# Neighbouring 1 MB weight blocks fetched by one 2 MB load in a decoder-layer kernel

## The chip, the cores and the metric

The kernel runs on the 8 cores of one Trainium2 chip. Every core computes 64 of the 512 tokens (and two halo tokens for the convolution) and reads all weights from memory for itself; nothing is exchanged between the cores. The metric is the time of the slowest core in microseconds. The median of three timed runs before the change is 977.56 us (977.18 to 981.63).

In the profile, PE is TensorE (matrix products), DVE is VectorE, ACT is ScalarE, POOL is GpSimd and SP is SyncE, which here only issues transfers. L544 is line 544 of the kernel before.

## The reference

One decoder layer in float32 with D = 2048 and 512 tokens:

```python
mod = silu(c) @ w_ada + b_ada                  # 2048 x 12288, six vectors
u = x * (1 + sc1) + sh1
y = token_mixer(u, ...)                        # in-projection, GLA heads, dilated attention, out-projection
x = layer_norm(ALPHA * x + (1 + g1) * y)
u = x * (1 + sc2) + sh2
y = conv_ffn(u, ...)                           # up 2048 x 11264, conv of width 3, silu gate, down 5632 x 2048
x = layer_norm(ALPHA * x + (1 + g2) * y)
```

What matters here is that each weight is used once: 96 blocks of `w_ada` (each 128 columns of the transposed matrix, 1 MB) and 197 blocks of the projections and the feed-forward matrices, some 293 MB per core.

## The kernel before, in words

**The plan.** `make_plan` writes the order of all work by hand as one list, `PLAN`, of steps. ACT, DVE and PE each walk through the same list and carry out their part of each step. `("ada", i)` is a dot product of a 1 MB block with silu(c): one DVE instruction on 128x2048 (L858). `("prep", h)` splits half a weight block, 128x1024, into a high and a low part: ACT copies it to a rounded format (L593), then DVE subtracts that from the raw half (L850). `("mm", h)` is the matrix products with that half. Around these lie the steps of attention, GLA, norms and convolution, many of them on DVE and ACT.

**The stream.** `stream_blocks` reads off the plan in which order the blocks are first needed; `RING_BLOCKS` is that order, without the small `x` tiles. SP issues the loads in this order (L530 to L548), one DMA of 1 MB for each block, 128 rows of 8 KB, one row per partition. The first eight projection blocks are smaller (912 KB, rows of 7296 bytes). The last block is fetched in two halves.

**The ring.** A block lands in one slot. Up to `FFN_BLOCK` (block 161 of 293), there are `RING = 5` slots, used in turn: block n in slot n % 5. From then on `MORE = 3` slots are added in memory that the first part has given back, and the order of slots is 1, 2, 3, 4, 0, 5, 6, 7, over and over. Before SP issues a load, it waits until DVE has finished the block that was in that slot (L539). Three stages can be told apart by the clock: up to about 216 us, 28 `ada` blocks and then a mix, with the eight small projection blocks every fifth; from 216 us to about 552 us blocks of both kinds and most of the attention work, still with five slots; from 552 us the feed-forward part with eight slots.

```python
                n = BLOCK_AT[item]
                if BEFORE[n] is not None:
                    sp.wait_ge(*freed(RING_BLOCKS[BEFORE[n]]))
                elif SLOTS[n] >= RING:
                    sp.wait_ge(S["y_step"], 8)
                source, size = block_source(item)
```

`block_ready` gives the semaphore and count on which ACT or DVE wait for a block: one semaphore for each slot, 16 for each load.

Of the kernel before, what the change touches and what calls it, by code (L numbers as in the profile page):

```python
# [23 lines left out]
F32 = mybir.dt.float32  # L24
# [5 lines left out]
P = 128  # L30
D = 2048
T = 512
KT = D // P
# [16 lines left out]
FIRST_W = (GH + FIRST_HEADS) * P + RANK  # L50
SLOT = 2048
HALF = SLOT // 2
RING = 5
MORE = 3
# [249 lines left out]
RING_BLOCKS = [b for b in BLOCKS if b[0] != "x"]  # L304
BLOCK_AT = {b: n for n, b in enumerate(RING_BLOCKS)}
FFN_BLOCK = BLOCK_AT["w", FIRST_HALF["ua", 0] // 2]

def ring_slots():

    late = [(FFN_BLOCK + i) % RING for i in range(RING)] + list(range(RING, RING + MORE))
    slots, before, count, last, seen = [], [], [], {}, {}
    for n in range(len(RING_BLOCKS)):
        s = n % RING if n < FFN_BLOCK else late[(n - FFN_BLOCK) % (RING + MORE)]
        slots.append(s)
        before.append(last.get(s))
        seen[s] = seen.get(s, 0) + 1
        count.append(seen[s])
        last[s] = n
    return slots, before, count  # L320

SLOTS, BEFORE, SLOT_COUNT = ring_slots()

def split_slots():

    start = FIRST_HALF["ua", 0]
    late = [(start + i) % W_RING for i in range(W_RING)] + list(range(W_RING, W_RING + W_MORE))
    slots = [h % W_RING if h < start else late[(h - start) % len(late)] for h in range(len(HALVES))]  # L330
    last, before = {}, []
    for h, s in enumerate(slots):
        before.append(last.get(s))
        last[s] = h
    return slots, before

W_SLOTS, W_BEFORE = split_slots()
ADA_ORDER = [i for step, i in PLAN if step == "ada"]
ADA_RANK = {i: r for r, i in enumerate(ADA_ORDER)}  # L340

def build(nc, x_t, x_nat, c_in, pos_rows, w_first, w_stream, w_ada_t, w_gate, vec, tok_rows, span_win,
          win_mask, band_bias, eye, folds, ln_sel, ln_rows, gnorm_rows, out):
    used = [nc.sbuf_base + 31 - (nc.sbuf_base + 31) % 32]

    def sb(name, shape, dt, at=None):
        size = int(np.prod(shape[1:])) * 4
        if at is None:
            at = used[0]  # L350
            used[0] += (size + 31) // 32 * 32
        assert at + size <= nc.sbuf_usable_end, (name, at + size - nc.sbuf_usable_end)
        return nc.alloc_sbuf_tensor_at(name, shape, dt, offset=at)

    ring = [sb(f"ring{s}", [P, SLOT], F32) for s in range(RING)]
    wH = [sb(f"wH{s}", [P, HALF], F32R) for s in range(W_RING)]
    wL = [sb(f"wL{s}", [P, HALF], F32R) for s in range(W_RING)]
    csil = sb("csil", [P, D], F32)
# [15 lines left out]
    def over(name, shape, dt, kb):  # L374

        return sb(name, shape, dt, at=base + int(kb * 1024) // 32 * 32)
# [92 lines left out]
    ring += [over(f"more{s}", [P, SLOT], F32, 8 * s) for s in range(MORE)]  # L469

    def bank(b, rows=P, cols=T):
        return ps[0:rows, b, 0:cols]

    def block_source(item):
        what, i = item
        if what == "ada":
            return w_ada_t[i], SLOT
        if i < KT // 2:
            return w_first[i], 2 * FIRST_W
        return w_stream[i - KT // 2], SLOT  # L480

    def freed(item):

        what, i = item
        if what == "ada":
            return S["ada_dot"], ADA_RANK[i] + 1
        return low_ready(2 * i + 1)

    def low_ready(h):
        return S["w_lo"], h + 1  # L490

    def block_ready(item):
        n = BLOCK_AT[item]
        return landed[SLOTS[n]], 16 * SLOT_COUNT[n]

    def raw_half(h):

        slot = ring[SLOTS[BLOCK_AT["w", h // 2]]]
        size = FIRST_W if HALVES[h][0] == "first" else HALF
        return slot[:, h % 2 * size:(h % 2 + 1) * size], size  # L500
# [22 lines left out]
    with nc.Block() as block:  # L523

        @block.sync
        def _(sp):

            sp.dma_start(c_row[0:1, :], c_in).then_inc(S["c_in"], 16)
            sp.dma_start(vecs[:], vec).then_inc(S["const_in"], 16)
            for item in BLOCKS:  # L530
                if item[0] == "x":
                    k = item[1]
                    if k >= X_RING:
                        sp.wait_ge(S["uf_ready"], k - X_RING + 1)
                    sp.dma_start(xk[:, k % X_RING, :], x_t[:, k, :]).then_inc(x_in[k % X_RING], 16)
                    continue
                n = BLOCK_AT[item]
                if BEFORE[n] is not None:
                    sp.wait_ge(*freed(RING_BLOCKS[BEFORE[n]]))  # L539
                elif SLOTS[n] >= RING:  # L540
                    sp.wait_ge(S["y_step"], 8)
                source, size = block_source(item)
                if n < len(RING_BLOCKS) - 1:
                    sp.dma_start(ring[SLOTS[n]][:, 0:size], source).then_inc(landed[SLOTS[n]], 16)  # L544
                else:

                    sp.dma_start(ring[SLOTS[n]][:, 0:HALF], source[:, 0:HALF]).then_inc(landed[SLOTS[n]], 16)
                    sp.dma_start(ring[SLOTS[n]][:, HALF:SLOT], source[:, HALF:SLOT]).then_inc(S["last_in"], 16)  # L548
# [21 lines left out]
        def _(act):  # L570
# [254 lines left out]
        def _(dve):  # L825
            V = nc.vector
# [18 lines left out]
            for step, i in PLAN:  # L845
                if step == "prep":
                    raw, size = raw_half(i)
# [4 lines left out]
                elif step == "ada":  # L852

                    slot = ring[SLOTS[BLOCK_AT["ada", i]]]
                    if ADA_RANK[i] == 0:
                        dve.wait_ge(S["silu_c"], 1)
                    dve.wait_ge(*block_ready(("ada", i)))
                    V.tensor_tensor_reduce(out=slot[:], in0=slot[:], in1=csil[:], scale=1.0, scalar=0.0,  # L858
                                           op0=ALU.mult, op1=ALU.add, accum_out=mod[:, i:i + 1])\
                        .then_inc(S["ada_dot"], 1)  # L860
                    if i == GATE1 + KT - 1:
# [25 lines left out]
                elif step == "u":  # L887
# [10 lines left out]
                    if k >= 2:  # L898
                        dve.wait_ge(S["ul_ready"], k - 1)
                    V.scalar_tensor_tensor(out=tmp4[:, k % 2, :], in0=xs, scalar=mod[:, SCALE1 + k:SCALE1 + k + 1],  # L900
                                           in1=xs, op0=ALU.mult, op1=ALU.add).then_inc(S["uf_ready"], 1)
                elif step == "ulow":
# [3 lines left out]
                                           scalar=mod[:, SHIFT1 + k:SHIFT1 + k + 1],  # L906
                                           in1=uH[:, k, :].bitcast(F32), op0=ALU.add, op1=ALU.subtract)\
                        .then_inc(S["ul_ready"], 1)
                elif step == "angles":

                    ang, turns = tmp4[:, 2, :], tmp4[:, 3, :]
# [23 lines left out]
                elif step == "la":  # L935
# [3 lines left out]
                                           in0=ps[:, 0:4, :].rearrange("p b t -> p (b t)"), scalar=0.0,  # L939
                                           in1=tmp4[:].rearrange("p b t -> p (b t)"), op0=ALU.min, op1=ALU.subtract)\  # L940
# [81 lines left out]
                elif step == "z":  # L1022

                    if i < KT:
# [3 lines left out]
                                               in1=zt[:, i % 3, :], op0=ALU.mult, op1=ALU.add)\  # L1028
# [58 lines left out]
                elif step == "final":  # L1087
# [13 lines left out]
                                           in1=lstat[:, 1, 5:6], op0=ALU.mult, op1=ALU.add).then_inc(S["both_ready"], 1)  # L1101
                    for c in range(2):
# [3 lines left out]
                                               in1=ln2r[:, 0, cols], op0=ALU.subtract, op1=ALU.mult).then_inc(S["scaled_ready"], 1)  # L1106
# [18 lines left out]
                elif step == "taps":  # L1125
# [4 lines left out]
                    for f in range(4):  # L1130
                        v = V_CONV + 4 * (FT * side + 4 * j + f)
                        V.scalar_tensor_tensor(out=y[:, f, :], in0=ps[:, HT_BANK[side], f * Q + 1:f * Q + 1 + OWN],
                                               scalar=vecs[:, v + 1:v + 2], in1=y[:, f, :], op0=ALU.mult, op1=ALU.add)\
                            .then_inc(S["tap_step"], 1)
                    for f in range(4):
# [3 lines left out]
                                               scalar=vecs[:, v:v + 1], in1=y[:, f, :], op0=ALU.mult, op1=ALU.add)\  # L1139
# [457 lines left out]
```

## Time and profile before

| | |
|---|---|
| timed runs, median of 3 | 977.56 us (977.18 to 981.63) |
| profiled execution, slowest core | span 964.0 us (cores: 958.9 to 964.0) |
| median less span | 13.6 us outside the span |
| PE busy / DVE busy / ACT busy | 837.7 / 846.9 / 578.0 us |
| DMA | 317.88 MB, mean 330 GB/s |
| ring loads | 140 + 96 + 48 of 1024 KB, 8 of 912 KB, 2 of 512 KB |

The span goes from the first to the last instruction of the slowest core. The profiled execution has no timed duration of its own beside the span; the 13.6 us are the difference between the span and the median of the timed runs, and are taken as lying outside it.
### The profile page before, as it was taken

How to read it: one execution, taken by the hardware profiler on the slowest of the kernel's cores; microseconds unless marked ns; L12 is line 12 of the kernel's file. 1: busy time of each engine (PE TensorE's matmuls, PEld its weight loads, DVE VectorE, ACT ScalarE, POOL GpSimd, SP SyncE). 2: the span in 40 equal slices, each digit the busy share in tenths (PEclk: the TensorE clock that was granted, in tenths of full speed). 3: DMA queues.
4: the chain of work that ended last, by engine and by line, in shares of the span. 5: the costliest groups of instructions: out<-in, count | busy, mean ns of one | idle time of the engine just before them, and what ended most of it. 6: DMA issues, size and time to landing. Idle time of an engine off the chain costs nothing.

```text
span 964.0 us, 10749 instructions; the slowest of 8 cores (958.9 to 964.0 us)
## 1 busy us (share of the span) xinstructions
PE 837.7 (87%) x3834; PEld 550.7 (57%) x3834; DVE 846.9 (88%) x1086; ACT 578.0 (60%) x828; POOL 11.3 (1%) x7
## 2 busy tenths in 40 slices
PE   2767868997898889979999799998987999989986
PEld 1545546784465467968875456554544555545553
DVE  7887888789999999988889889987989988878987
ACT  1311213545444554747676599786776877978873
POOL 0000000000000000000000000000004000000000
PEclk9998999998999999999999889999998999999998
DMA  8999999998999999999999999999999999999993
GB/s 274 329 332 328 343 339 342 341 336 293 335 343 346 318 343 332 330 343 342 329 335 343 344 325 338 344 336 324 346 349 331 339 348 346 330 348 345 341 335 127
DMA packets 46777, 317.88 MB, mean 330 GB/s; under 512 B 5283, under 2 KB 5605, under 8 KB 9856
## 3 DMA queue, kind: packets, MB, share of 16 engines
q1 hardware_dynamic: 45074, 311.32, 95.0%
q10 hardware_dynamic: 1651, 5.89, 2.1%
q8 instruction: 30, 0.49, 0.2%
q14 instruction: 22, 0.18, 0.1%
HBM read 316.40 MB, written 0.52 MB: 329 GB/s over the span
## 4 chain that ended last, share of the span: by engine, by line
DMA 45%; DVE 35%; PE 11%; ACT 5%; issue 4%; DVEq 0%; SPq 0%; ACTq 0%
DMA ring<-w_stream 19%; DMA more<-w_stream 15%; DVE wL L850 14%; PE ps L1155 11%; DMA ring<-w_ada_t 9%; DVE ring L858 8%; DVE wLmore L850 4%; ACT wH L593 3%; DMA ring<-w_first 1%; DVE zL L1034 1%; ACT u2f L795 1%; DVE kA L953 1%; DVE wsum L1000 0%; DMA vecs<-vec 0%; DVE tmp L949 0%
## 5 line engine op out<-in xcount | busy, mean ns | idle before, releaser
L850 DVE TENSOR_TENSOR wL<-ring,wH 128x1024 fp32r<-128x1024 f32 (+1 forms) x230 | 268.3, 1210 | 53.7 <-ACT wH L593 53.2
L593 ACT ACTIVATE wH<-ring 128x1024 fp32r<-128x1024 f32 (+1 forms) x230 | 230.7, 1044 | 110.2 <-DMA ring<-w_stream 98.0
L858 DVE CUSTOM_DVE_ANT_0 ring<-ring,csil 128x2048 f32<-128x2048 f32 x96 | 218.4, 2285 | 15.0 <-DMA ring<-w_ada_t 14.7
L1155 PE MATMUL ps<-uH,wH 128*128 128x512 f32 x208 | 89.1, 429 | 49.4 <-DVE uL L905 29.3
L850 DVE TENSOR_TENSOR wLmore<-ring,wHmore 128x1024 fp32r<-128x1024 f32 x68 | 85.2, 1299 | 7.9 <-ACT wHmore L593 7.7
L1155 PE MATMUL ps<-uL,wH 128*128 128x512 f32 x208 | 87.3, 420 | 0.0
L1155 PE MATMUL ps<-uH,wL 128*128 128x512 f32 x208 | 87.3, 420 | 0.0
L850 DVE TENSOR_TENSOR wLmore<-more,wHmore 128x1024 fp32r<-128x1024 f32 x64 | 75.1, 1217 | 6.7 <-ACT wHmore L593 6.7
L1155 PEld LDWEIGHTS ps<-uH,wH 128*128 128x128 f32 x208 | 41.0, 197 | 68.5 <-issue 35.0
L596 ACT ACTIVATE uH<-tmp,mod 128x512 fp32r<-128x512 f32 x16 | 11.6, 723 | 112.9 <-DVE tmp L900 112.9
L593 ACT ACTIVATE wHmore<-ring 128x1024 fp32r<-128x1024 f32 x68 | 68.5, 1058 | 15.3 <-DMA ring<-w_stream 14.2
L1155 PE MATMUL ps<-wHmore,u2H 128*66 128x512 f32 x176 | 72.1, 410 | 5.3 <-DVE wLmore L850 5.3
L1155 PE MATMUL ps<-wHmore,u2L 128*66 128x512 f32 x176 | 71.6, 407 | 0.0
L593 ACT ACTIVATE wHmore<-more 128x1024 fp32r<-128x1024 f32 x64 | 64.0, 1051 | 12.2 <-DMA more<-w_stream 12.0
L1155 PE MATMUL ps<-wH,u2H 128*66 128x512 f32 x176 | 70.0, 398 | 1.3 <-DVE wL L850 1.3
L1155 PE MATMUL ps<-wLmore,u2H 128*66 128x512 f32 x176 | 71.1, 404 | 0.0
L1155 PE MATMUL ps<-wH,u2L 128*66 128x512 f32 x176 | 70.4, 400 | 0.0
L1155 PE MATMUL ps<-wL,u2H 128*66 128x512 f32 x176 | 70.1, 398 | 0.0
L1155 PE MATMUL ps<-PT,xn 128*128 128x264 f32 x256 | 62.6, 393 | 0.3 <-ACT zt L707 0.3
L1155 PEld LDWEIGHTS ps<-PT,xn 128*128 128x128 f32 x256 | 48.1, 194 | 9.4 <-issue 1.6
L1155 PE MATMUL ps<-wH,zH 128*66 128x128 f32 (+1 forms) x192 | 47.1, 270 | 5.8 <-DVE wL L850 4.8
L1155 PEld LDWEIGHTS ps<-uH,wL 128*128 128x128 f32 x208 | 41.2, 198 | 11.3
(218 smaller groups left out, 1481.2 us busy)
## 6 DMA issues: line engine op xcount, KB each, us to landing
ring<-w_stream SPq DMA_DIRECT2D x140, 1024.0 KB, 15.8
ring<-w_ada_t SPq DMA_DIRECT2D x96, 1024.0 KB, 12.4
more<-w_stream SPq DMA_DIRECT2D x48, 1024.0 KB, 20.7
ring<-w_first SPq DMA_DIRECT2D x8, 912.0 KB, 13.6
xk<-x_t SPq DMA_DIRECT2D x16, 256.0 KB, 14.1
xn<-x_nat ACTq DMA_DIRECT2D x4, 1024.0 KB, 11.5
ring<-w_stream SPq DMA_DIRECT2D x2, 512.0 KB, 19.7
out<-outf SPq DMA_DIRECT2D x2, 256.0 KB, 2.1
```

What stands on the lines that cost most here:

```text
L593: A_(split_half(i)[0][:, 0:size], raw, ACT.Copy).then_inc(S["w_hi"], 1)
L596: A_(uH[:, i, :], tmp4[:, i % 2, :], ACT.Identity, bias=mod[:, SHIFT1 + i:SHIFT1 + i + 1])\
L795: A_(u2f[:, k, :], ps[:, UT_BANK[c % 2], f * Q:(f + 1) * Q], ACT.Identity, scale=lnA[:, 0, k:k + 1], bias=lnA[:, 1, k:k + 1]).then_inc(S[" ...
L850: V.tensor_tensor(lo[:, 0:size], raw, hi[:, 0:size].bitcast(F32), ALU.subtract)\
L858: V.tensor_tensor_reduce(out=slot[:], in0=slot[:], in1=csil[:], scale=1.0, scalar=0.0, op0=ALU.mult, op1=ALU.add, accum_out=mod[:, i:i + 1])\
L953: V.tensor_tensor(kA[:, i, :], t1, t2, ALU.add).then_inc(S["rot_step"], 1)
L1034: V.tensor_tensor(zL[:, k, :], zt[:, (i - 1) % 3, :], zH[:, k, :].bitcast(F32), ALU.subtract)\
L1155: return nc.tensor.matmul(out_, lhsT, rhs, start=first, stop=last, skip_group_check=True)
```

## The change

Two blocks that follow each other in the stream and lie in neighbouring slots are fetched by one load of 2 MB, 128 rows of 16 KB. For that the slots 0 to 4 become one tensor and 5 to 7 another, at the same addresses as before, and all streamed weights lie in one array, in the order of the loads; in a pair's part of it each partition's two 8 KB rows stand behind each other. SP issues a pair at the place of its first block, after it has waited for both slots. Both blocks report by the semaphore of the first slot, so each is ready when the whole 2 MB are. Small blocks (912 KB) are not paired, nor are the last two blocks, nor slots 4 and 5, nor blocks on either side of `FFN_BLOCK`. The work of ACT, DVE and PE on the blocks is unchanged.

```diff
+def ring_loads():
+    loads, load_of, turn, turns, offset, n = [], [], [], {}, 0, 0
+    while n < len(RING_BLOCKS):
+        pair = (n + 2 < len(RING_BLOCKS) and SLOTS[n + 1] == SLOTS[n] + 1 and SLOTS[n + 1] != RING
+                and block_width(RING_BLOCKS[n]) == SLOT
+                and (n + 1 < FFN_BLOCK or n >= FFN_BLOCK))
+        count = 2 if pair else 1
+        width = sum(block_width(RING_BLOCKS[n + c]) for c in range(count))
+        turns[SLOTS[n]] = turns.get(SLOTS[n], 0) + 1
+        loads.append((n, count, offset, width))
+        load_of += [len(loads) - 1] * count
+        turn.append(turns[SLOTS[n]])
+        offset += P * width
+        n += count
+    return loads, load_of, turn, offset
...
     def block_ready(item):
-        n = BLOCK_AT[item]
-        return landed[SLOTS[n]], 16 * SLOT_COUNT[n]
+        load = LOAD_OF[BLOCK_AT[item]]
+        return landed[SLOTS[LOADS[load][0]]], 16 * LOAD_TURN[load]
...
-                n = BLOCK_AT[item]
-                if BEFORE[n] is not None:
-                    sp.wait_ge(*freed(RING_BLOCKS[BEFORE[n]]))
-                elif SLOTS[n] >= RING:
-                    sp.wait_ge(S["y_step"], 8)
-                source, size = block_source(item)
+                if BLOCK_AT[item] not in LOAD_AT:
+                    continue
+                n, count, offset, width = LOAD_AT[BLOCK_AT[item]]
+                for m in range(n, n + count):
+                    if BEFORE[m] is not None:
+                        sp.wait_ge(*freed(RING_BLOCKS[BEFORE[m]]))
+                    elif SLOTS[m] >= RING:
+                        sp.wait_ge(S["y_step"], 8)
+                source, target = load_source(offset, width), load_target(SLOTS[n], width)
                 if n < len(RING_BLOCKS) - 1:
-                    sp.dma_start(ring[SLOTS[n]][:, 0:size], source).then_inc(landed[SLOTS[n]], 16)
+                    sp.dma_start(target, source).then_inc(landed[SLOTS[n]], 16)
```

Counted out by this rule: of 293 blocks 226 go in 113 pairs, 64 pairs among the first 161 blocks and 49 behind them; 67 stay single. With five slots a turn of the ring is mostly pair (0, 1), pair (2, 3), single 4; while the small blocks are in it (blocks 5 to 39), single 0, pair (1, 2), pair (3, 4). With eight slots it is pair (1, 2), pair (3, 4), single 0, pair (5, 6), single 7.

## Rows read from the trace of the kernel before

**Rows 1.** Spans of the cores, the slowest one: span, mean granted clock.
```profile
core 3: 964.0 us, clock 0.957
```

**Rows 2.** The page, part 1: busy us, share of the span, instructions.
```profile
PE 837.7 (87%) x3834; PEld 550.7 (57%) x3834; DVE 846.9 (88%) x1086; ACT 578.0 (60%) x828; POOL 11.3 (1%) x7
```

**Rows 3.** The page, part 3: queue, packets, MB, share of 16 engines.
```profile
q1 hardware_dynamic: 45074, 311.32, 95.0%
q10 hardware_dynamic: 1651, 5.89, 2.1%
q8 instruction: 30, 0.49, 0.2%
```

**Rows 4.** The page, part 4: the chain that ended last, by engine.
```profile
DMA 45%; DVE 35%; PE 11%; ACT 5%; issue 4%; DVEq 0%; SPq 0%; ACTq 0%
```

**Rows 5.** Three stages: length, busy us of engines, granted clock, DMA share, GB/s.
```profile
24.00:216.00 192.00, 156.43 (x592) 115.50 (x593) 159.00 (x184) 55.16 (x68) 0.00 (x0) 0.93 0.99 336
216.00:552.00 336.00, 299.14 (x1682) 216.08 (x1680) 308.72 (x395) 195.24 (x312) 0.00 (x0) 0.96 0.98 334
600.00:912.00 312.00, 290.01 (x1211) 167.12 (x1210) 275.62 (x364) 246.71 (x337) 11.13 (x3) 0.98 1.00 341
```

**Rows 6.** SP's ring loads by line L544, stages 24:216, 216:552, 552:930; us to landing.
```profile
DMA to landing us min/median/max: 8.6/13.4/16.8
...
L544 SPq DMA_DIRECT2D ring<-w_stream x56: 327/328/555, 225.6 to 548.7; - x56
L544 SPq DMA_DIRECT2D ring<-w_ada_t x46: 327/328/328, 219.3 to 468.9; - x46
L544 SPq DMA_DIRECT2D more<-w_stream x3: 327/476/548, 547.2 to 548.1; - x3
DMA to landing us min/median/max: 5.2/10.8/17.8
...
DMA to landing us min/median/max: 8.7/20.7/23.5
```

**Rows 7.** One of the two best of forty stretches of 24 us, columns as rows 5.
```profile
792.00:816.00 24.00, 24.00 (x106) 14.13 (x105) 20.83 (x26) 17.83 (x24) 0.00 (x0) 1.00 1.00 347
```

**Rows 8.** Queue of SP in 24:144 (first) and 600:912 us (second), columns as rows 3.
```profile
q1 hardware_dynamic: 7036, 39.44, 97.4%
...
q1 hardware_dynamic: 14532, 105.81, 99.5%
```

**Rows 9.** DVE at the start, in time: start us, length us, line, operation.
```profile
12.88 2.28 DVE L858 CUSTOM_DVE_ANT_0 ring<-ring,csil 128x2048 f32<-128x2048 f32 x1
...
15.44 2.29 DVE L858 CUSTOM_DVE_ANT_0 ring<-ring,csil 128x2048 f32<-128x2048 f32 x1 [0.28 <-DMA ring<-w_ada_t]
```

**Rows 10.** Groups by line: ACT's split (page, part 5), DVE's ring work in 216:552.
```profile
L593 ACT ACTIVATE wH<-ring 128x1024 fp32r<-128x1024 f32 (+1 forms) x230 | 230.7, 1044 | 110.2 <-DMA ring<-w_stream 98.0
...
L850 DVE TENSOR_TENSOR wL<-ring,wH 128x1024 fp32r<-128x1024 f32 x106 | 124.3, 1217 | 16.1 <-ACT wH L593 15.9
L858 DVE CUSTOM_DVE_ANT_0 ring<-ring,csil 128x2048 f32<-128x2048 f32 x49 | 111.0, 2282 | 0.1
```

**Rows 11.** SP's issues at 214.7 and 225.6 us, each with us to landing.
```profile
L544 SPq DMA_DIRECT2D ring<-w_stream x1: 328/328/328, 214.7 to 214.7; - x1
DMA to landing us min/median/max: 9.0/9.0/9.0
...
L544 SPq DMA_DIRECT2D ring<-w_stream x1: 328/328/328, 225.6 to 225.6; - x1
DMA to landing us min/median/max: 5.2/5.2/5.2
```

**Rows 12.** SP's issues at 456.4 and 461.2 us, each with us to landing.
```profile
L544 SPq DMA_DIRECT2D ring<-w_ada_t x1: 328/328/328, 456.4 to 456.4; - x1
DMA to landing us min/median/max: 6.1/6.1/6.1
...
L544 SPq DMA_DIRECT2D ring<-w_ada_t x1: 328/328/328, 461.2 to 461.2; - x1
```

**Rows 13.** Waits in 216:552 us: us in total, times, longest.
```profile
ACT wH L593 <- DMA ring<-w_stream: 55.5, 29, 6.9
```

More of the change, by code:

```diff
@@ L323, with block_width @@
 SLOTS, BEFORE, SLOT_COUNT = ring_slots()
+def block_width(item):
+    what, i = item
+    return 2 * FIRST_W if what == "w" and i < KT // 2 else SLOT
+def ring_loads():
[13 more added lines that the diff above has]
+    return loads, load_of, turn, offset
+LOADS, LOAD_OF, LOAD_TURN, STREAM_SIZE = ring_loads()
+LOAD_AT = {load[0]: load for load in LOADS}
 def split_slots():
@@ L340, with build @@
 ADA_RANK = {i: r for r, i in enumerate(ADA_ORDER)}
-def build(nc, x_t, x_nat, c_in, pos_rows, w_first, w_stream, w_ada_t, w_gate, vec, tok_rows, span_win,
+def build(nc, x_t, x_nat, c_in, pos_rows, w_all, w_gate, vec, tok_rows, span_win,
           win_mask, band_bias, eye, folds, ln_sel, ln_rows, gnorm_rows, out):
@@ L353, in sb @@
         return nc.alloc_sbuf_tensor_at(name, shape, dt, offset=at)
-    ring = [sb(f"ring{s}", [P, SLOT], F32) for s in range(RING)]
+    ring_near = sb("ring_near", [P, RING * SLOT], F32)
     wH = [sb(f"wH{s}", [P, HALF], F32R) for s in range(W_RING)]
@@ L468, in build, with load_source, load_target @@
     wL += [over(f"wLmore{s}", [P, HALF], F32R, kb + 4) for s, kb in enumerate((128, 24, 56, 64))]
-    ring += [over(f"more{s}", [P, SLOT], F32, 8 * s) for s in range(MORE)]
+    ring_more = over("ring_more", [P, MORE * SLOT], F32, 0)
+    ring = [ring_near[:, s * SLOT:(s + 1) * SLOT] for s in range(RING)]
+    ring += [ring_more[:, s * SLOT:(s + 1) * SLOT] for s in range(MORE)]
     def bank(b, rows=P, cols=T):
         return ps[0:rows, b, 0:cols]
[L474 to L480, printed above, removed]
+    def load_source(offset, width):
+        return w_all[offset:offset + P * width].rearrange("(p f) -> p f", p=P)
+    def load_target(slot, width):
+        at = slot % RING * SLOT
+        return (ring_near if slot < RING else ring_more)[:, at:at + width]
     def freed(item):
@@ L536, in _ @@
                     continue
-                n = BLOCK_AT[item]
-                if BEFORE[n] is not None:
-                    sp.wait_ge(*freed(RING_BLOCKS[BEFORE[n]]))
-                elif SLOTS[n] >= RING:
-                    sp.wait_ge(S["y_step"], 8)
-                source, size = block_source(item)
+                if BLOCK_AT[item] not in LOAD_AT:
[7 more added lines that the diff above has]
+                source, target = load_source(offset, width), load_target(SLOTS[n], width)
                 if n < len(RING_BLOCKS) - 1:
-                    sp.dma_start(ring[SLOTS[n]][:, 0:size], source).then_inc(landed[SLOTS[n]], 16)
+                    sp.dma_start(target, source).then_inc(landed[SLOTS[n]], 16)
                 else:
-                    sp.dma_start(ring[SLOTS[n]][:, 0:HALF], source[:, 0:HALF]).then_inc(landed[SLOTS[n]], 16)
-                    sp.dma_start(ring[SLOTS[n]][:, HALF:SLOT], source[:, HALF:SLOT]).then_inc(S["last_in"], 16)
+                    sp.dma_start(target[:, 0:HALF], source[:, 0:HALF]).then_inc(landed[SLOTS[n]], 16)
+                    sp.dma_start(target[:, HALF:SLOT], source[:, HALF:SLOT]).then_inc(S["last_in"], 16)
             for c in range(2):
@@ L857, in _ @@
                     dve.wait_ge(*block_ready(("ada", i)))
-                    V.tensor_tensor_reduce(out=slot[:], in0=slot[:], in1=csil[:], scale=1.0, scalar=0.0,
+                    V.tensor_tensor_reduce(out=slot, in0=slot, in1=csil[:], scale=1.0, scalar=0.0,
                                            op0=ALU.mult, op1=ALU.add, accum_out=mod[:, i:i + 1])\
@@ L1506 @@
                                   wi[:, off_lr:off_lr + RANK]], axis=1))
-    w_first = np.ascontiguousarray(first.reshape(P, KT // 2, 2 * FIRST_W).transpose(1, 0, 2))
+    w_first = first.reshape(P, KT // 2, 2 * FIRST_W).transpose(1, 0, 2)
     q_at = [0, off_aq, off_aq + T, off_g, off_g + T]
@@ L1535 @@
     w_stream = w_stream.reshape(-1, P, SLOT)
-    w_ada_t = np.ascontiguousarray(w_ada[0].T).reshape(6 * KT, P, D)
+    w_ada_t = w_ada[0].T.reshape(6 * KT, P, D)
+    w_all = np.empty(STREAM_SIZE, f32)
+    for n, count, offset, width in LOADS:
+        rows = w_all[offset:offset + P * width].reshape(P, width)
+        for place, (what, i) in enumerate(RING_BLOCKS[n:n + count]):
+            of = w_ada_t[i] if what == "ada" else w_first[i] if i < KT // 2 else w_stream[i - KT // 2]
+            rows[:, place * SLOT:place * SLOT + of.shape[1]] = of
     w_gate = np.concatenate([np.asarray(w_gla_gate)[0], np.asarray(b_gla_gate)[0][None]])
@@ L1568 @@
         eye[t, 1, (t + HALO) % Q] = 1.0
-    shared = {"c_in": np.ascontiguousarray(np.asarray(c).reshape(1, D)), "w_first": w_first, "w_stream": w_stream,
-              "w_ada_t": w_ada_t, "w_gate": w_gate, "eye": eye, "folds": folds, "ln_sel": ln_sel,
+    shared = {"c_in": np.ascontiguousarray(np.asarray(c).reshape(1, D)), "w_all": w_all, "w_gate": w_gate,
+              "eye": eye, "folds": folds, "ln_sel": ln_sel,
               "ln_rows": ln_rows, "gnorm_rows": gnorm_rows}
@@ L1584 @@
             "vec": own_vec, **own_constants, **shared})
-    order = ("x_t x_nat c_in pos_rows w_first w_stream w_ada_t w_gate vec tok_rows span_win win_mask "
+    order = ("x_t x_nat c_in pos_rows w_all w_gate vec tok_rows span_win win_mask "
              "band_bias eye folds ln_sel ln_rows gnorm_rows").split()
```

## The prediction

> **What bounds the kernel now.** I read the spans first: core 3 is the slowest with 964.0 us [rows 1]; the 13.6 us between this span and the median of the timed runs, 977.6 us, I leave unchanged. The busy times [rows 2] name no single engine: DVE is busy for 88% and PE for 87%. The queues do: the packets of SP's queue alone take 95% of the 16 DMA engines' time, and with ACT's and the instruction fetches it is 97% [rows 3]. The chain of waits gives DMA 45% and DVE 35% [rows 4]. The table by stage says how these two share the time [rows 5]: in every stage the DMA engines are busy for 98 to 100%, at 334 to 341 GB/s, and DVE for 83% (159.00 of 192), 92% (308.72 of 336) and 88% (275.62 of 312). So the stream bounds the kernel nearly everywhere, and in the middle stage DVE is almost a second bound.
>
> How much reserve the stream has is shown by the time from a load's issue to its landing [rows 6]. The shortest is 5.2 us, with nothing ahead of it. At 341 GB/s a block of 1.049 MB takes 3.1 us, so 2.1 us are latency, and what a load takes above 5.2 us it spends behind other loads. The median reserve is 13.4 - 5.2 = 8.2 us in the first stage, 10.8 - 5.2 = 5.6 us in the middle, and 20.7 - 5.2 = 15.5 us with eight slots. The change acts on two things: what a byte costs on the DMA engines, and this reserve.
>
> **What the larger rows save.** A pair has 128 packets of data instead of 256 and 16 reports instead of 32, so 113 pairs drop 113 x 144 = 16272 packets. A packet's fixed cost follows from two stretches with different mixtures [rows 8]. In 24:144 us a packet takes 0.974 x 120 x 16 / 7036 = 265.8 ns at 39.44 MB / 7036 = 5605 bytes, in 600:912 us 0.995 x 312 x 16 / 14532 = 341.8 ns at 7281 bytes. That is 0.0453 ns per byte and 11.6 ns per packet. 16272 x 11.6 ns / 16 = 12 us less. Two other readings bound it. The queues of the whole page [rows 3] give 325.1 ns at 6907 bytes (q1) and 196.2 ns at 3568 bytes (q10), so 0.0386 ns per byte and 58 ns per packet, which would be 59 us less. From the other side stand the 16 KB packets of q8: 0.002 x 964 x 16 / 30 = 1028 ns each, against 2 x 383 ns for two 8 KB packets by the first line; 14464 pairs of rows at 262 ns more would be 237 us longer. Those packets go to another place than the ring and overlap nothing of ours, so I take this end as a reason for a chance of a loss and not as a size. I take 12 us: it is the reading within one queue and one kind of load. The best 24 us of the kernel ran at 347 GB/s [rows 7], 1.8% above 341, and 226 blocks x 3.10 us = 701 us is the time of the paired bytes; 1.8% of that is again 12 us.
>
> The stream already moves at a rate near what the stretches reach. The Trainium skill (HBM Reference, "Specifications") puts a core's share at about 358 GB/s when both cores of a memory domain stream; the trace's 341 lies 5% below it, so by that page the most that could be had is 35 us on the paired bytes. Another page of the Trainium skill (DMA: Bandwidth & Descriptors, "Rules for kernel authors") asks for 128 partitions and at least 1 MiB for each DMA for full bandwidth; the loads of before meet that, and by this rule the change would save nothing here and the sum would come out 12 us higher.
>
> **What the coarser ring costs.** A pair is requested only when its second slot is free, and its first block is usable only when the second has landed. For the first block that is one block's period later at the request, and 3.1 us later at the landing: some 6.3 us of reserve. Per turn of the ring it can be set out with the stage's averages.
>
> Middle stage, 216:552 us: SP issues 56 + 46 + 3 = 105 loads [rows 6], three of them to new slots, so 336 / 102 = 3.29 us for each block, and five blocks 16.5 us. DVE is busy for 308.72 / 102 = 3.03 us per block, of which (124.3 + 111.0) / 102 = 2.31 us are the ring's own instructions [rows 10]. Now a slot comes round in 2.1 (latency) + 3.1 (transfer) + 1.0 (ACT's first half, 1044 ns) + 3.0 = 9.3 us, so there are 7.2 us to spare for the times when DVE does something else. A pair needs 2.1 + 6.2 + 1.0 + 6.1 = 15.4 us: 1.1 us to spare. Nearly every burst of other DVE work is then lost on the stream. The 5.6 us median reserve, less than 6.3, says the same.
>
> How much is lost, at the least: the stream runs dry where a pair's second slot comes free later than 2.1 us before all earlier loads have landed. The second block of the first such pair was issued at 225.6 us; the last load ahead of the pair was issued at 214.7 and landed 9.0 us later, at 223.7 [rows 11]. So 225.6 + 2.1 - 223.7 = 4.0 us dry. The last is that of 461.2 us, behind a load that landed at 456.4 + 6.1 = 462.5: 0.8 us [rows 12]. Of the 42 pairs of the stage 11 come out so, 15 us together. At the most: if the late landing of the first block (3.1 us) also makes DVE late, 28 of the 42 pairs are short, by 71 us together. DVE often takes a block several microseconds after it lands, which hides this; where it waits (ACT waits for the stream 29 times, 55.5 us in the stage [rows 13]) it does not. Beyond the 15 us and the 11 x 3.1 = 34 us of the same pairs, the other 17 pairs are short by 22 us; half of those make 11. I take 15 + 11 = 26 us, nearer the low end, because I count the landing of the eleven not at all.
>
> First stage: the reserve of 8.2 us (shortest 8.6 - 5.2 = 3.4 us) is above 6.3 in the median, and DVE's bursts are short; I take 0, with 5 us as the upper end. Eight slots: eight blocks are 24.8 us, a pair's turn 2.1 + 6.2 + 1.0 + 2 x 2.73 (275.62 / 101) = 14.8 us, so 10 us to spare, and 15.5 us of reserve: 0. The stream's late start in a stage isn't made good there, as the DMA engines are at 100% [rows 5].
>
> Start: the first dot product runs at 12.88 us and the second at 15.44 us, as its block lands [rows 9]. Now both wait for the second: 2.5 us later for all that follows, bounds 0 (it is lost in a later wait) and 3.1. End: the last two blocks stay single; 0. SP issues 113 loads fewer, of 0.33 us each [rows 6], off the path: 0. ACT, DVE and PE have the same instructions, and the addresses in the ring are the same: 0. SP's `x` tiles and single loads stand behind a pair's second wait in its program; each was requested over 8 us ahead, so 0 in the first stage.
>
> **Sum.** +26 + 2.5 - 12 = +16.5 us: a span of 980.5 us and, with the 13.6 us, 994 us.
>
> **Rivals.**
> *The larger rows run much faster.* For it speaks the 58 ns reading; against it, that the stream is already at 341 with a best of 347. Midway between 12 and 59 us is 36 us: 28.5 - 36 = -7.5, so 970 us. It decides from 28.5 / 701 = 4.1% more rate on the paired loads. A smaller fall of the ring's cost would help it: at 15 us for the ring, 2.5% is enough. Chance 0.25 with all results faster by over 0.5%.
> *Both cancel.* 15 us + 2.5 for the ring and a rate 2.5% better: 977.6 us. Chance 0.10. A change of 0.5%, 5 us, is about what a measurement of this kernel can tell from none.
> *The rows bring nothing or lose.* The 16 KB rows may be cut into 8 KB packets again, or be dearer as q8's are: then the -12 goes, and 28.5 us give 1006 us; a loss of 1% more on 701 us makes 1013. Chance 0.17.
> My forecast, between 984 and 1004, has the remaining 0.48. Faster 0.25, same 0.10, slower 0.65. For the whole range I go from 967 (the first rival with some more rate) to 1008.
>
> **What would show it.** In the profile after: q1 with about 28800 packets for the same 311 MB (if it still has 45000, the rows were cut). The rate in 600:912 us, where the ring has reserve: 345 to 347 GB/s by the forecast, over 355 by the first rival, at or below 341 by the last. In the middle stage: the DMA share falls from 0.98 to near 0.91, and the landing of its last block comes some 25 us later; if that share stays at 0.98, the ring's cost was wrong. The first dot product at about 15.4 us. The forecast fails if the eight-slot stage gains more than 4% or the middle stage loses under 10 us.

## The result, and the profile after

The changed kernel takes 1015.83 us (median of 4 runs, 1010.98 to 1021.77) against 977.37 us before in the same batch: a ratio of 1.0379, 95% interval 1.0343 to 1.0415, so 37 us slower (34 to 41). Three further batches, below, gave ratios of 1.037, 1.0314 and 1.0385. The direction is the predicted one. The size is not: 16.5 us were forecast, and 1015.8 us lie outside the range of 967 to 1008.

The page of the changed kernel, slowest core; first the span, then part 1 (busy us), then from part 3 SP's, ACT's and the instruction queue (packets, MB, share of 16 engines), and the chain by engine from part 4:

```profile
span 1015.1 us, 10747 instructions; the slowest of 8 cores (998.0 to 1015.1 us)
...
PE 858.0 (85%) x3834; PEld 560.9 (55%) x3834; DVE 843.9 (83%) x1086; ACT 571.7 (56%) x828; POOL 11.4 (1%) x7
...
q1 hardware_dynamic: 28802, 311.31, 89.8%
q10 hardware_dynamic: 1651, 5.89, 2.0%
q8 instruction: 30, 0.49, 0.2%
...
DMA 56%; DVE 31%; ACT 5%; PE 4%; issue 3%; SPq 0%; DVEq 0%; ACTq 0%
```

The packets fell from 45074 [rows 3] to 28802, exactly the 16272 of the prediction, so the 16 KB rows are there. DVE's work is the same (843.9 us against 846.9 [rows 2]). What SP's packets took, the share times the span, is 0.898 x 1015.1 = 911.6 us against 0.950 x 964.0 = 915.8: the stream's own work fell by 4 us only. All queues together leave the DMA engines idle for 7.9% of 1015.1 us, 80 us, against 2.6% of 964.0, some 25 us [rows 3]. The loss is idle time of the engines that the kernel is bound by. The chain says less: DMA has 56% of it against 45% [rows 4], but 53% in the control of the next section, and PE 4% in both of these, so nothing there points to TensorE or its clock.

The same kernel by stage (length, busy us of PE, PEld, DVE, ACT, POOL, granted clock, DMA share, GB/s):

```profile
24.00:216.00 192.00, 152.55 (x561) 111.99 (x562) 151.71 (x176) 49.14 (x60) 0.00 (x0) 0.90 0.96 319
216.00:552.00 336.00, 284.19 (x1575) 207.42 (x1574) 284.08 (x366) 177.44 (x294) 0.00 (x0) 0.93 0.88 307
552.00:600.00 48.00, 34.83 (x149) 20.05 (x148) 37.09 (x46) 26.02 (x39) 0.00 (x0) 0.90 0.88 312
600.00:912.00 312.00, 293.73 (x1199) 168.99 (x1198) 270.98 (x356) 242.78 (x332) 11.16 (x3) 0.95 0.98 333
```

The DMA share fell from 0.99 to 0.96 in the first stage and from 0.98 to 0.88 in the middle [rows 5]. The middle stage is where the prediction looked for it (0.91 forecast). The first stage also fell, and there I had booked nothing. The stretches are cut by the clock, and the changed kernel is late: it first loads into the added slots at 590.9 us, where the kernel before did at 547.2 [rows 6]. So most of 552 to 600 us is still its five-slot stage, and the step to eight slots lies at the start of the last stretch.

```profile
L576 SPq DMA_DIRECT2D ring_more<-w_all x2: 328/376/424, 590.9 to 591.2; - x2
```

In 600:912 us the rate is not the 345 to 347 GB/s forecast but 333 at a share of 0.98, which is 340 while the engines are busy, as before.

DVE at the start (start us, length us), where the first block now waits for the second:

```profile
15.58 2.29 DVE L890 CUSTOM_DVE_ANT_0 ring_near<-ring_near,csil 128x2048 f32<-128x2048 f32 x1 [1.51 <-DMA ring_near<-w_all]
```

It begins at 15.58 us in place of 12.88 [rows 9], 2.7 us later, as forecast.

Two cautions. The 13.6 us between span and median don't lie outside the span, as the part ahead took them to: the profiled execution of the changed kernel took 1016.99 us with a span of 1015.1, so 1.9 us lie outside. The kernel before was profiled in an execution shorter than its timed ones, as it seems (that execution has no time of its own); the control of the next section, which is timed equal to it, was profiled at 973.2 us. The forecast doesn't suffer, as it added the same 13.6 us on both sides. Below, stages are compared with that control.

The other is that the time is that of the slowest core, and the change drives the cores apart. In the timed runs of the kernel before, two neighbouring cores (0 and 1, 2 and 3, and so on) end 2 to 3 us apart (median); in those of the change, 9 to 11 us, and which of the two is ahead changes from run to run. The profile above shows it:

```profile
core 4: 1015.1 us, clock 0.934
core 5: 1004.3 us, clock 0.946
```

So the slowest core ends 7 to 10 us behind the median core, where it was 2.5 to 5 before. In the three later batches the change costs the median core 28 to 33 us and the slowest 31 to 38. Why neighbours part was not tested.

### The profile page after: what moved, and what is told of

The parts are those of the page before. It is cut to its first block, busy times and chain, and to the rows that moved or that the text cites. A ratio compares the mean times of both kernels' runs of the same rounds, so it can differ in the third digit from the quotient of the medians.

```text
span 1015.1 us, 10747 instructions; the slowest of 8 cores (998.0 to 1015.1 us)
## 1 busy us (share of the span) xinstructions
PE 858.0 (85%) x3834; PEld 560.9 (55%) x3834; DVE 843.9 (83%) x1086; ACT 571.7 (56%) x828; POOL 11.4 (1%) x7
## 3 DMA queue, kind: packets, MB, share of 16 engines
q1 hardware_dynamic: 28802, 311.31, 89.8%
## 4 chain that ended last, share of the span: by engine, by line
DMA 56%; DVE 31%; ACT 5%; PE 4%; issue 3%; SPq 0%; DVEq 0%; ACTq 0%
DMA ring_near<-w_all 42%; DMA ring_more<-w_all 14%; DVE wL L882 11%; DVE ring_near L890 9%; DVE wLmore L882 5%; PE ps L1187 4%; ACT wH L625 3%; DVE uL L937 1%; DVE yc L1164 1%; DVE yc L1170 1%; ACT u2f L827 0%; DVE wsum L1032 0%; DVE zL L1066 0%; ACT wHmore L625 0%; DVE prod L1178 0%
## 5 line engine op out<-in xcount | busy, mean ns | idle before, releaser
L882 DVE TENSOR_TENSOR wL<-ring_near,wH 128x1024 fp32r<-128x1024 f32 (+1 forms) x230 | 267.4, 1211 | 74.4 <-ACT wH L625 74.1
L625 ACT ACTIVATE wH<-ring_near 128x1024 fp32r<-128x1024 f32 (+1 forms) x230 | 228.3, 1043 | 159.6 <-DMA ring_near<-w_all 147.7
L890 DVE CUSTOM_DVE_ANT_0 ring_near<-ring_near,csil 128x2048 f32<-128x2048 f32 x96 | 218.1, 2286 | 35.7 <-DMA ring_near<-w_all 35.5
L882 DVE TENSOR_TENSOR wLmore<-ring_near,wHmore 128x1024 fp32r<-128x1024 f32 x68 | 83.7, 1286 | 8.9 <-ACT wHmore L625 8.7
L628 ACT ACTIVATE uH<-tmp,mod 128x512 fp32r<-128x512 f32 x16 | 11.6, 723 | 119.5 <-DVE tmp L932 119.5
L625 ACT ACTIVATE wHmore<-ring_near 128x1024 fp32r<-128x1024 f32 x68 | 67.2, 1050 | 18.2 <-DMA ring_near<-w_all 17.6
L882 DVE TENSOR_TENSOR wLmore<-ring_more,wHmore 128x1024 fp32r<-128x1024 f32 x64 | 74.6, 1218 | 1.3 <-ACT wHmore L625 1.3
L625 ACT ACTIVATE wHmore<-ring_more 128x1024 fp32r<-128x1024 f32 x64 | 63.4, 1056 | 0.2 <-PE ps L1187 0.2
L882 DVE TENSOR_TENSOR wL<-ring_more,wH 128x1024 fp32r<-128x1024 f32 x32 | 37.8, 1221 | 23.5 <-ACT wH L625 23.5
L1187 PE MATMUL ps<-wH,zH 128*66 128x128 f32 (+1 forms) x192 | 46.7, 268 | 11.8 <-DVE wL L882 10.8
## 6 DMA issues: line engine op xcount, KB each, us to landing
ring_near<-w_all SPq DMA_DIRECT2D x97, 2048.0 KB, 11.6
ring_near<-w_all SPq DMA_DIRECT2D x42, 1024.0 KB, 12.1
xk<-x_t SPq DMA_DIRECT2D x16, 256.0 KB, 11.9
ring_near<-w_all SPq DMA_DIRECT2D x2, 512.0 KB, 16.5
```

What stands on the lines that cost most here:

```text
L625: A_(split_half(i)[0][:, 0:size], raw, ACT.Copy).then_inc(S["w_hi"], 1)
L628: A_(uH[:, i, :], tmp4[:, i % 2, :], ACT.Identity, bias=mod[:, SHIFT1 + i:SHIFT1 + i + 1])\
L882: V.tensor_tensor(lo[:, 0:size], raw, hi[:, 0:size].bitcast(F32), ALU.subtract)\
L890: V.tensor_tensor_reduce(out=slot, in0=slot, in1=csil[:], scale=1.0, scalar=0.0, op0=ALU.mult, op1=ALU.add, accum_out=mod[:, i:i + 1])\
L1187: return nc.tensor.matmul(out_, lhsT, rhs, start=first, stop=last, skip_group_check=True)
```

## The experiments

Times are given as the difference to the kernel before in the same batch (about 974 us), worked out from the ratio. "Block n" is the n-th of the 293 streamed blocks. Where a fence of a diff leaves lines out, it says so with three dots.

**The place of the data alone.** One array in the new order, and no pairs:

```diff
-                and (n + 1 < FFN_BLOCK or n >= FFN_BLOCK))
+                and False)
```

> Undoes the pairs and keeps the rest of the change: every block is fetched by a 1 MB load with 8 KB rows, from the one array. Theory A (the loss is the coarser ring alone, where the array lies costs nothing): the time of before, 977 us, within 2 us. Rival B (part of the loss is the place of the data in one array): 980 to 1000 us, with a rate below 341 GB/s in 600:912 us.

Measured: ratio 1.0007 (0.9992 to 1.0022), 975.0 us. The array costs nothing; rival B falls. This kernel is the control for the traces.

**Only the pairs with eight slots, and only those with five.**

```diff
-                and (n + 1 < FFN_BLOCK or n >= FFN_BLOCK))
+                and n >= FFN_BLOCK)          # late_pairs
+                and n + 1 < FFN_BLOCK)       # early_pairs
```

> Pairs only from FFN_BLOCK on, where the ring has eight slots: 49 of the 113 pairs, 98 MB in 16 KB rows. Theory A (a 16 KB packet costs what two 8 KB packets cost, 770 ns against 2 x 383, and the reserve of eight slots holds): 977 us plus 0 to 5 us for the step from five to eight slots. Rival C (my prediction's term: 11.6 ns saved for each of 49 x 144 packets on 16 engines, 5 us): 972 us, if the step costs nothing. Rival D (the coarse ring costs here too): 985 us or more.

> Pairs only ahead of FFN_BLOCK, with five slots: 64 of the 113 pairs. Theory A: all but 0 to 5 us of the loss of 38 us is here, 1010 to 1015 us. Rival D (the eight-slot stage carries a good part of it): under 1003 us.

Measured: late pairs 1.0055 (1.004 to 1.007), 5.4 us; early pairs 1.031 (1.0292 to 1.0329), 30 us. Together 36 us, about the whole loss: the parts add up and most is in the five-slot part. Early pairs came out at 1004 us, a little under the expected 1010 to 1015. The trace of the late pairs has its loss at one place, behind the step. The 24 us there, late pairs first, then the control (slowest cores, columns as above):

```profile
564.00:588.00 24.00, 22.57 (x99) 13.20 (x98) 22.29 (x27) 21.25 (x29) 0.00 (x0) 0.97 0.78 255
```

```profile
564.00:588.00 24.00, 24.00 (x108) 14.31 (x107) 24.00 (x28) 22.66 (x28) 0.00 (x0) 1.00 0.99 327
```

A share of 0.78 for 24 us is 5 us of idle DMA engines. SP's issues on core 3 say why; late pairs first, then the control (start us, length of the merged group, operation):

```profile
549.85 0.92 SPq L576 DMA_DIRECT2D ring_more<-w_all  x2
564.00 7.09 SPq L576 DMA_DIRECT2D ring_near<-w_all  x3
```

```profile
549.58 1.77 SPq L576 DMA_DIRECT2D ring_more<-w_all  x3
551.39 19.22 SPq L576 DMA_DIRECT2D ring_near<-w_all  x5
```

While DVE works on the norm ahead of the feed-forward part it frees no slot (in the late pairs, core 3, between 548.5 and 563.9 us). The control still requests the block for slot 1, which is free, at 551.4 us. The pair of slots 1 and 2 has to wait for slot 2 and is issued at 564.0 us; until then nothing is requested behind 550.8.

**The pairs clear of the step.** The late pairs, without the first 24 blocks of the stage:

```diff
-                and (n + 1 < FFN_BLOCK or n >= FFN_BLOCK))
+                and n >= FFN_BLOCK + 24)
```

> Pairs only from 24 blocks after FFN_BLOCK on, so clear of the step from five to eight slots: 40 of the 113 pairs, 80 MB in 16 KB rows. Pairs from FFN_BLOCK on took 5 us, of which the trace shows all between blocks 160 and 190. Theory A: within 2 us of before. Rival C (rows save 11.6 ns for each of 40 x 144 packets over 16 engines): 4 us below before. Rival D (eight slots lose too): 3 us or more above.

Measured: 0.9999 (0.9985 to 1.0013). So in steady state with eight slots 2 MB loads cost nothing, and what 80 MB in 16 KB rows save is 1.5 us at most by the interval of these 12 runs; the 4 us of rival C are outside it.

**The coarse ring without the large rows.** The kernel before, its 1 MB loads with 8 KB rows, but with both kinds of coarseness. `PARTNER` holds the pairs by the rule of the change:

```diff
+                if PARTNER.get(n, n) < n:
+                    continue
+                both = range(n, PARTNER.get(n, n) + 1)
+                for m in both:
+                    if BEFORE[m] is not None:
+                        sp.wait_ge(*freed(RING_BLOCKS[BEFORE[m]]))
...
+                    for m in both:
+                        source, size = block_source(RING_BLOCKS[m])
+                        sp.dma_start(ring[SLOTS[m]][:, 0:size], source).then_inc(landed[SLOTS[m]], 16)
...
+                    if PARTNER.get(n, n) > n and i % 2 == 0:
+                        act.wait_ge(*block_ready(RING_BLOCKS[n + 1]))
...
+                    if PARTNER.get(n, n) > n:
+                        dve.wait_ge(*block_ready(RING_BLOCKS[n + 1]))
```

SP waits for the slots of both blocks and then issues two loads of 1 MB; at a pair's first block ACT and DVE wait for the second's landing as well.

> The kernel before with its three arrays and 1 MB loads of 8 KB rows, but coarse as the change makes it: a pair's two loads are issued when both slots are free, and the first block is used only when both have landed. It separates the rows from the ring. Theory A (rows bring nothing and lose nothing): the time of the change, 1016 us, within 4 us. Rival C (larger rows save 12 us): 1024 to 1030 us. Rival E (a 2 MB load with 16 KB rows itself costs on the stream): 1005 us or less.

Measured: 1.0423 (1.0405 to 1.0441), 41 us. To size the rows against it, the change ran beside it twice:

> The coarse ring with 1 MB loads of 8 KB rows, beside the change itself on the same chip. Theory A (rows bring nothing): the ratio to before is that of the change within 0.2%. Rival I (the larger rows give back a little where the stream has run dry and the memory isn't the limit): 3 to 7 us slower than the change.

> The change itself, for the comparison with the coarse ring of 8 KB rows on the same chip: 1010 to 1016 us by all theories.

Measured: 1.0378 (1.0334 to 1.0422) against 1.0314 (1.0274 to 1.0354).

> The coarse ring with 8 KB rows. If 16 KB rows save 5 us, 5 us above the change; if they save what I predicted, 12 us; if nothing, level.

> The change itself, beside its own ring with 8 KB rows: a ratio of 1.031 to 1.038 to the kernel before, as in its three runs so far.

Measured: 1.0421 (1.0406 to 1.0436) against 1.0385 (1.036 to 1.041), 1015.3 against 1011.0 us. The ring's coarseness by itself makes the whole loss and more, and the 16 KB rows give back 4 to 6 us of it (0.0036 and 0.0064 of 974), rival I rather than theory A, and not the 12 us of the prediction. By the median core the gain is 4.7 us in the one batch and 4.9 in the other. SP's queue on the pages of the last two, the coarse ring with 8 KB rows and the change, points the same way:

```profile
q1 hardware_dynamic: 45074, 311.32, 90.3%
```

```profile
q1 hardware_dynamic: 28802, 311.31, 90.0%
```

With spans of 1012.3 and 1008.4 us these are 914.1 and 907.6 us of packet time, 6.5 us apart; in the batch before, 0.900 x 1008.0 = 907.2 and 0.902 x 1002.7 = 904.4 us are 2.8 apart.

**Each half of the coarseness.** The same edit in parts: only the loads issued together, or only the first block waiting for the second's landing.

> The kernel before with one half of the coarseness: a pair's two loads (1 MB, 8 KB rows) are issued together when both slots are free, but each block is used as soon as it has landed. Theory A (the later request lets the stream run dry, the later landing matters less): 25 to 32 us above before, so 1000 to 1007 us. Rival F (both halves count alike, since they take the same reserve): 12 to 20 us above before. Rival G (the landing is what costs): under 10 us above.

> The other half: each load is issued as soon as its own slot is free, as before, but the first block of a pair is used only when the second has landed. Theory A: 5 to 12 us above before. Rival F: 12 to 20 us above before. Rival G: 25 us or more above.

> The changed kernel itself once more, beside the kernels that take its ring apart. All theories: 1010 to 1016 us, ratio 1.035 to 1.042.

Measured: request alone 1.0144 (1.0106 to 1.0182), 14 us; landing alone 1.0146 (1.0129 to 1.0162), 14 us; the change in the same batch 1.037 (1.035 to 1.039). Rival F: both halves count alike. Theory A, by which the later request was the dear half, falls. And they don't add: 14 + 14 = 28, while both together, with the same 8 KB rows, cost 37 to 41 us (11, 14 and 33 to 38 us by the median core).

**Less reserve without any pair.** Four slots in place of five ahead of `FFN_BLOCK`:

```diff
-        s = n % RING if n < FFN_BLOCK else late[(n - FFN_BLOCK) % (RING + MORE)]
+        s = n % (RING - 1) if n < FFN_BLOCK else late[(n - FFN_BLOCK) % (RING + MORE)]
```

> The kernel before with four slots in place of five ahead of FFN_BLOCK, each 1 MB block requested and used by itself: 3.1 us less reserve for every block. If the loss of the change is missing reserve (6.3 us for each pair's first block), this costs some 14 to 25 us, like one half of the coarseness or a little more, as every block loses it. If the loss comes from the paired loads themselves, under 8 us.

Measured: 1.0133 (1.011 to 1.0156), 13 us. So some 3 us of reserve cost about the same by whichever way they go: a slot less, a later request, a later landing (the first takes them from all of the first 161 blocks, the other two from the first block of each pair). Two of them at once cost 2.6 to 2.9 times as much. The DMA share in 216:552 us; four slots, then the change of the same batch:

```profile
216.00:552.00 336.00, 290.28 (x1621) 209.28 (x1620) 296.54 (x378) 186.73 (x302) 0.00 (x0) 0.94 0.94 319
```

```profile
216.00:552.00 336.00, 284.80 (x1576) 208.66 (x1574) 284.79 (x369) 176.19 (x293) 0.00 (x0) 0.93 0.89 308
```

**The start and the first stage alone.**

```diff
-                and (n + 1 < FFN_BLOCK or n >= FFN_BLOCK))
+                and n + 1 < 60)
```

> Pairs only among blocks 0 to 59, the start and the first stage, where I had predicted 2.5 us for the start and nothing for the ring. By the traces so far (4 to 5 us at block 59, of which 2.6 are there at block 0): 3 to 5 us above before. If later stages absorb it: within 2 us of before.

Measured: 1.0083 (1.0054 to 1.0112), 8 us, more than the expected 3 to 5 and the forecast 2.5. But the median core of these runs is only 2.7 us later than before (972.6 against 969.9), which is the start alone; the rest is the slowest core's distance to it, 6.3 us in place of 2.6. In the late pairs likewise the median core is 1.9 us later, of the 5.4 us timed.

**The loss, block by block.** Each kernel was profiled, and in the traces one can read when DVE ends its work on the n-th block it takes. The table gives that end less the control's, in us, as the median of the eight cores, at the start, at the end of the first stage, of the five-slot part, 20 blocks behind the step, and at the last block:

| kernel | 1st | 60th | 161st | 181st | 293rd |
|---|---|---|---|---|---|
| change, four profiles | 2.7 to 3.1 | 1.5 to 5.2 | 24.4 to 32.4 | 26.9 to 36.5 | 23.0 to 35.4 |
| coarse ring, 8 KB rows, three profiles | 2.5 to 3.0 | 3.4 to 6.5 | 25.6 to 34.5 | 29.4 to 38.6 | 27.6 to 36.8 |
| early pairs | 2.9 | 3.6 | 28.6 | 28.6 | 27.9 |
| late pairs | 0.4 | 0.1 | -0.4 | 5.0 | 1.1 |
| later request alone | 0.0 | 1.4 | 11.9 | 12.6 | 11.3 |
| later landing alone | 3.0 | 2.6 | 11.9 | 13.1 | 11.6 |
| four slots | 0.2 | -0.9 | 11.8 | 12.1 | 10.6 |
| first pairs | 2.9 | 4.4 | 3.9 | 4.1 | 3.0 |

In the change the first stage adds -1 to 2 us to the start's 3, the middle stage 23 to 27 us, and the step 2.5 to 4 us, of which part is made up later; the late pairs make up most of theirs. A profile is one execution, so differences of 1 or 2 us mean little here.

**Smaller rows, and a finer ring.** Every 1 MB block in two loads of 512 KB with 4 KB rows; first with the ring as it was, then with a semaphore for each half, so that a half is requested and used by itself.

```diff
-                if n < len(RING_BLOCKS) - 1:
+                if n < len(RING_BLOCKS) - 1 and size == SLOT:
+                    sp.dma_start(ring[SLOTS[n]][:, 0:HALF], source[:, 0:HALF]).then_inc(landed[SLOTS[n]], 16)
+                    sp.dma_start(ring[SLOTS[n]][:, HALF:SLOT], source[:, HALF:SLOT]).then_inc(landed[SLOTS[n]], 16)
+                elif n < len(RING_BLOCKS) - 1:
                     sp.dma_start(ring[SLOTS[n]][:, 0:size], source).then_inc(landed[SLOTS[n]], 16)
```

> The kernel before with every 1 MB block fetched as two loads of 512 KB with 4 KB rows, issued together on one semaphore; the ring is as before. It doubles the packets of the wide blocks, 284 x 144 = 40900 more. Theory A (a packet's own cost is hidden behind the memory's rate): within 3 us of before. Rival C (11.6 ns for each packet over 16 engines): 30 us above before, 1004 us.

> The other way round: a finer ring. Each block is fetched in two halves (4 KB rows) with a semaphore each; a half of a projection block is requested as soon as DVE is done with the half that lay there, and used as soon as it has landed itself. Theory A: more reserve for the five-slot stages; the 0.02 of DMA idle in 216:552 us mostly goes, and the start is some 1 us earlier: 4 to 8 us below before, if 4 KB rows cost nothing. Rival C: 25 us above before. Rival H (the reserve of before is enough, and the stream sets the end): within 2 us of before.

Measured: 4 KB rows 1.0377 (1.0329 to 1.0425), 37 us slower; with the finer ring 1.0349 (1.0304 to 1.0394), 34 us. Here rival C comes nearest (30 us expected), and theory A misses by far. The edit makes the rows smaller and the loads more numerous at once; which of the two costs was not separated. SP's queue with 4 KB rows, whose span was 1006.1 us:

```profile
q1 hardware_dynamic: 85970, 311.34, 94.3%
```

That is 948.8 us of packet time against 0.942 x 973.2 = 916.8 in the control: 32 us for 40896 packets more, 12.5 ns for each over 16 engines. From 8 KB to 16 KB, 2.8 to 6.5 us for 16272 fewer are 3 to 6 ns. The steady part of the eight-slot stage, in the order 4 KB rows, control, change (fourth batch), all core 3, and the change once more on core 0:

```profile
648.00:888.00 240.00, 216.96 (x884) 123.76 (x883) 205.63 (x260) 182.60 (x245) 11.21 (x3) 0.96 1.00 333
```

```profile
648.00:888.00 240.00, 221.85 (x911) 128.41 (x910) 210.66 (x273) 188.62 (x261) 11.14 (x3) 0.96 1.00 340
```

```profile
648.00:888.00 240.00, 224.50 (x913) 129.23 (x912) 208.70 (x273) 183.75 (x253) 11.14 (x3) 0.96 1.00 340
648.00:888.00 240.00, 221.76 (x901) 126.50 (x902) 208.44 (x273) 184.40 (x255) 11.10 (x3) 0.96 1.00 342
```

With engines that are always busy, halving the rows costs 2%. Doubling them brings a little: core 3 is the lowest of the eight in this profile of the change. As means of the eight cores, 8 KB rows ran at 339 GB/s in the control and at 339 to 340 in the coarse rings, 16 KB rows at 340 in the changed kernel's first profile and at 342 in its three others, and at 341 in the late pairs against the control's 339 in the same batch. That is 0.5 to 0.8% within a batch, so 2 to 3 us on the 340 us of the eight-slot part, a little more than the 1.5 us that the timed settled pairs allow. The finer ring may save 3 us on the coarser one at equal rows (the intervals overlap), far less than its rows cost. No version of this study beats the kernel before; the control and that with settled pairs equal it.

## Why the prediction was wrong, step by step

**The bound, and the way of the loss: held.** The stream bounds the kernel, and a pair's first block loses reserve on both its request and its landing. The coarse ring without the large rows shows that this alone makes the loss; four slots show that missing reserve costs as much without any pair.

**Start, 2.5 us: held.** 2.7 us in the trace.

**The middle stage, +26 us: held as a size, and partly by luck.** By the blocks in the traces it is 23 to 27 us in the change and 25 in the early pairs; by the timed parts, 30 - 8 = 22. But my ends were 15 and 71 us, and taking half of the other 17 pairs was a guess. Its make-up was not right either: the 15 us "at the least" from the later request are 10.5 us when the request alone is late (11.9 - 1.4), the later landing alone gives 9.3 (11.9 - 2.6), and some 5 us come only when both are there.

**First stage, 0 us: badly reasoned, and its size is open.** I compared the median reserve, 8.2 us, with the 6.3 us that a pair takes, and took nothing. The shortest reserve was 3.4 us by the same row [rows 6]: an average above the need says nothing of the loads below it. The DMA share of 0.96 is 0.03 x 192 = 6 us of idle engines, but the blocks show about 2 us of it, or less, as lost time at the 60th. On the slowest core, first pairs cost 8 us less 2.7 for the start, about 5 (3 to 8); on the median core they cost nothing beyond the start.

**The step to eight slots, 0 us: failed.** I gave the stage's average for its first turn. There DVE is away with the norm, slot 1 is free and slot 2 is not, and the pair has to wait for both: 5.4 us in the timed late pairs, 2.5 to 5 in the blocks of the traces. The rows of the step weren't among those that I read.

**Eight like cores: a term that I never wrote down.** The sum is worked out on one core and added to the slowest. The change also moves the slowest core away from the median one, by 2.5 to 7 us more than before in the three later batches. Part of what is booked above as first stage and step is this.

**The rows, -12 us: failed by their size.** They gave 4 to 6 us. The 11.6 ns for each packet came from two stretches that differ in their share of packets under 8 KB, and it is a good figure for that: 4 KB rows, 37 us slower in time and 32 us in packet time, are near the 30 it gives. I carried the line on to 16 KB, where no row of the kernel lay. The best 24 us, 347 GB/s [rows 7], were no sign of what larger rows give, as the change's steady rate is 340 to 342.

**Sum.** On the slowest core +2.7 start, +5 first stage, +22 middle, +5.4 step are 35 us, against 36 to 38 for the change in three batches and 31 in the fourth; the 22 contain what the rows give back. Forecast were 2.5 + 0 + 26 + 0 - 12. Of the 20 us by which the forecast missed on the slowest core, about 7 are the rows, 5 the first stage, 5 the step, and the rest lies within the intervals. On the median core, which lost 28 to 33 us, the rows are the largest miss.

**Rivals.** That the rows run much faster, 970 us, needed 4.1% more rate and got at most 0.7% in packet time (6.5 of 914). That they bring nothing, at 1006 us, was the nearest in time, and its sign, a rate at or below 341, came out on the first page (333, or 340 while busy). But the rows weren't cut (28802 packets) and do bring 4 to 6 us; what lifts the time above it are the ring's cost and the slowest core. The rule of the Trainium skill (DMA: Bandwidth & Descriptors, "Rules for kernel authors"), that 128 partitions and at least 1 MiB for each DMA suffice for full bandwidth, gave 12 us more than my sum. In the steady stage the traces agree with it to within 1%: 339 to 340 GB/s with 1 MB loads and 340 to 342 with 2 MB loads. The 358 GB/s that the page HBM Reference of the Trainium skill gives as a core's share ("Specifications (TRN2)") were reached in no stage, and the 35 us that the prediction works out from them are 33 (701 us less 341/358 of it); with rows of 4, 8 or 16 KB the steady rate was 333 to 342.

**What stays open.** Where the rows' 4 to 6 us are won: 1 to 3 us fit the steady rate of the eight-slot part, and the rest lies ahead of it; the packets may be cheaper where the ring has just run dry, but no run here separates that. Why neighbouring cores part, by 9 to 11 us in the change. And why two losses of some 3 us of reserve cost 13 to 14 us each and 37 to 41 us together: it fits the picture that first only the thinnest places of the reserve are touched, and then most of the middle stage, but this is argued and not shown.

## What to carry to other kernels

When loads of a ring are merged, count the reserve (time from issue to landing, less that of a load with nothing ahead) at its shortest and at every change of stage, not at its median: where it falls below what the merging takes, the stream can run dry. Merging two neighbours takes one block's period at the request and another at the landing, and here the two together cost 2.6 to 2.9 times one. Where the slowest of several cores is the measure, look at the median core too, or a spread between the cores is taken for a cost of a stage. A cost for each packet, read off where rows are small, held here for making rows smaller; whether larger rows bring anything has to be tried where the ring can't run dry, for instance in the part with the most slots.

## What the runs showed of the hardware

With each of 8 cores streaming at a DMA share of 1.00 (648 to 888 us, means of the eight cores), 1 MB loads with rows of 8 KB moved at 339 to 340 GB/s and rows of 16 KB at 340 to 342; the same blocks in 512 KB loads with 4 KB rows moved at 334 and cost the kernel 37 us. Two neighbouring cores ended 2 to 3 us apart in the kernel before (median of its timed runs), 9 to 11 us apart in the change, and some 9 in the kernels with 4 KB rows. In every timed run on record the time lies 1.8 to 3.9 us above the slowest core's span. One execution's span may be 10 us away from that of another kernel with the same timed median (964.0 and 973.2 us at 977.4 and 975.0), so single profiles are no measure for stage losses of a few microseconds.
